# Making the missing halves of the rounded rows of x in the first batch, from the entry buffers, and storing them

**Profiler page.** One profiled execution on the slowest core, in us unless ns is written; L12 is line 12 of the kernel. 1 busy time (PEld: TensorE's weight loads), 2 busy tenths in 40 slices (PEclk: granted clock), 3 DMA queues, 4 the chain that ended last, 5 costly groups with the idle time before them and its releaser, 6 DMA issues. The chain is left out here.

```text
span 1769.6 us, 28246 instructions
## 1 busy us (share of the span) xinstructions
PE 1713.2 (97%) x10536; PEld 1414.9 (80%) x10536; DVE 1169.8 (66%) x1722; ACT 673.3 (38%) x1038; POOL 837.4 (47%) x602
## 2 busy tenths in 40 slices
PE   7999999999999999999999889999999999999996
PEld 6888888888888888888787668887888877888885
DVE  7756675454656555656569776787665448778886
ACT  4333334332422455444552523332334233333342
POOL 4544454544444766656534344444434330355552
PEclk9999999999999999999999899999999999999998
DMA  8999798896998766776777922333333269777876
GB/s 263 334 318 346 253 318 284 287 311 230 339 337 312 245 237 233 258 241 228 247 265 250 312 94 89 109 97 97 97 111 122 79 204 348 247 252 253 285 251 231
DMA packets 216012, 416.47 MB, mean 235 GB/s; under 512 B 24506, under 2 KB 25279, under 8 KB 215876
## 3 DMA queue, kind: packets, MB, share of 16 engines
q1 hardware_dynamic: 200746, 367.51, 61.5%
q10 hardware_dynamic: 15130, 47.15, 7.6%
HBM read 339.05 MB, written 75.51 MB: 234 GB/s over the span
## 5 line engine op out<-in xcount | busy, mean ns | idle before, releaser
L890 POOL TENSOR_TENSOR w_sum<-in_raw,in_raw 128x512 f32<-128x512 f32 x219 | 302.0, 1380 | 290.1 <-PE prj L952 153.1
L952 PE MATMUL prj<-in_hi,w_hi 128*128 128x512 f32 x840 | 328.8, 391 | 9.4 <-DVE w_lo L2247 8.4
L952 PE MATMUL prj<-in_hi,w_lo 128*128 128x512 f32 x840 | 327.6, 390 | 0.0
L952 PE MATMUL prj<-in_lo,w_hi 128*128 128x512 f32 x840 | 327.6, 390 | 0.0
L914 POOL TENSOR_SCALAR w_hi<-w_sum 128x512 fp32r<-128x512 f32 x63 | 102.8, 1631 | 262.3 <-DMA w_sum<-in_w 245.2
L1378 ACT ACTIVATE w_hi<-w_sum 128x512 fp32r<-128x512 f32 x219 | 135.3, 626 | 165.2 <-POOL w_sum L890 161.3
L952 PEld LDWEIGHTS prj<-in_hi,w_hi 128*128 128x128 f32 x840 | 158.0, 188 | 44.2 <-issue 9.4
L907 POOL TENSOR_TENSOR w_lo<-in_raw,w_hi 128x512 fp32r<-128x512 f32 x88 | 120.5, 1374 | 150.0 <-ACT w_hi L1378 150.0
L923 POOL TENSOR_TENSOR raws<-raws 128x512 f32<-128x512 f32 x80 | 111.3, 1394 | 164.4 <-DMA raws<-in_wo 164.2
L952 PEld LDWEIGHTS prj<-in_lo,w_hi 128*128 128x128 f32 x840 | 158.1, 188 | 33.2 <-issue 0.5
L952 PEld LDWEIGHTS prj<-in_hi,w_lo 128*128 128x128 f32 x840 | 158.1, 188 | 32.7
(11 more groups left out here) (187 smaller groups left out, 3021.1 us busy)
## 6 DMA issues: line engine op xcount, KB each, us to landing
in_raw<-in_wi SPq DMA_DIRECT2D x528, 256.0 KB, 4.4
raws<-in_wo SPq DMA_DIRECT2D x184, 256.0 KB, 3.8
arena<-z_scratch ACTq DMA_DIRECT2D x56, 512.0 KB, 4.6
z_scratch<-acc_in SPq DMA_DIRECT2D x88, 256.0 KB, 4.9
y_in<-y_scratch SPq DMA_DIRECT2D x80, 256.0 KB, 4.7
mv_hi<-comb_scratch SPq DMA_DIRECT2D x72, 256.0 KB, 4.6
mv_lo<-comb_scratch SPq DMA_DIRECT2D x72, 256.0 KB, 5.2
w_sum<-in_w SPq DMA_DIRECT2D x60, 256.0 KB, 2.9
```

Source lines behind the costliest of these rows:

```text
L890: nc.gpsimd.tensor_tensor(w_sum[wslot(n)][:], in_raw_buf(a), in_raw_buf(b), ALU.add if sign > 0 else ALU.subtract).then_inc(in_wsum, 1)
L952: last = nc.tensor.matmul(out, wt[wslot(n)][:, i % GRAN, :], mv[j % 2][:, i, :], start=(i == 0 and wt is w_hi and mv is in_hi), stop=(i == ...
```

**Timings so far.**

- time, median of 3 runs: 1774.76 us (1773.87 to 1776.66)
- the profiled execution, its own time: 1771.45 us
- its span in the profile: 1769.6 us
- TensorE (PE) busy: 1713.2 us, 97%
- VectorE (DVE) busy: 1169.8 us, 66%
- ScalarE (ACT) busy: 673.3 us, 38%
- GpSimd (POOL) busy: 837.4 us, 47%
- DMA: 416.47 MB, mean 235 GB/s
- HBM: 339.05 MB read, 75.51 MB written

**Task.**

```python
def hybrid_layer(x, w_in, norm_gain, lb, ..., w_out, cos, sin):
    h = rmsnorm(x, norm_gain)
    proj = einsum('bsd,de->bse', h, w_in)          # S 1024, D 2048, 7552 columns
    aq, af, ai, ag, bq, bk, bv, bg, cq, ck, cv, cg = split_columns(proj)
    ya = hgrn2_group(aq, af, ai, lb, hgrn_gain) * silu(ag)      # 6 heads, gated recurrence
    yb = band_attention_group(bq, bk, bv, rel_bias) * silu(bg)  # 5 heads, band of 9 chunks of 64
    yc = retention_group(cq, ck, cv, cos, sin) * silu(cg)       # 5 heads, chunkwise retention
    y = concatenate([ya, yb, yc])
    return x + einsum('bse,ed->bsd', y, w_out)
# and a last rmsnorm with final_gain; everything float32
```

**Patch.** The 16 entries of the last two products that are made (of seven) load, as the first of their two terms, just those eighths of x that the standard rows lack in split form. After such an entry has served its sum, ScalarE (`pure_high`) and VectorE (`pure_low`) split this term alone, within the entry buffer, and in the next step ScalarE issues two stores of 256 KB each to `comb_scratch` (`store_pure`). These entries move from steps 4 to 11 of their product to the steps 2, 3, 5, 6, 8, 9, 11, 12; their loads stand at v+3 and v+4 of SyncE's program instead of v+2, but for the first two, and a load waits until the stores out of its buffer have landed. `comb_scratch` is laid out anew, so that both halves of a row come in one transfer of 512 KB for the high and one for the low part. The first standard tile waits for these loads alone; the loads of raw x, `h_high` and `h_low` are gone.

```diff
--- before.py
+++ after.py
@@ -198,7 +198,7 @@
 def build(nc, xT, wi, w, wo, gain, lbl, hgain, relb, fgain, ident_d, level_d, rot_d, dec_d, outT):
     y_dram = nc.dram_tensor("y_scratch", (UNITS, P, SEQ), F32, kind="Internal").ap()
     z_dram = nc.dram_tensor("z_scratch", (TO, P, SEQ), F32, kind="Internal").ap()
-    comb_dram = nc.dram_tensor("comb_scratch", (7, HK, 2, P, HALF), F32, kind="Internal").ap()
+    comb_dram = nc.dram_tensor("comb_scratch", (2, HK, P, 9, HALF), F32, kind="Internal").ap()
     rel_dram = nc.dram_tensor("rel_scratch", (B_HEADS, BAND + P), F32, kind="Internal").ap()
 
     with ExitStack() as ctx:
...
@@ -248,6 +249,7 @@
         stage = sb("stage", [P, SEQ])
         x_even = over("x_even", [P, SEQ], part_at)
         x_entry = [x_even, rstd]
+        entry_r = [over("x_even_r", [P, SEQ], part_at, F32R), over("rstd_r", [P, SEQ], rstd_at, F32R)]
         in_raws = [over(f"in_raw{m}", [P, HALF], (at + 15 * row, at + 31 * row, stage_at)[m // 2] + m % 2 * row // 2)
                    for m in range(IN_RAWS)]
         level = sb("level", [P, SMALL, P], I8)
...
@@ -505,12 +507,25 @@
         def in_comb_at(v):
 
             j, p = divmod(v, IN_PAIRS)
+            if j in (4, 5):
+                return [HK * j + PURE_AT.index(p)] if p in PURE_AT else []
             return [HK * j + p - OPEN] if j < 6 and OPEN <= p < OPEN + HK else []
 
-        entry_loads = [[len(in_terms(idx)) for idx in range(e, IN_COMBS, 2)] + [1] * HK for e in range(2)]
+        PURE0 = 4 * HK
+        PURE_AT = [2, 3, 5, 6, 8, 9, 11, 12]
+        ENTRY_USES = IN_COMBS // 2
+
+        entry_loads = [[len(in_terms(idx)) for idx in range(e, IN_COMBS, 2)] for e in range(2)]
+
+        def entry_stores(e, uses):
+            return 2 * len([idx for idx in range(e, 2 * uses, 2) if idx >= PURE0])
+
+        def entry_free(e, uses):
+
+            return 16 * (sum(entry_loads[e][0:uses]) + entry_stores(e, uses))
 
         def entry_count(e, use):
-            return 16 * sum(entry_loads[e][0:use + 1])
+            return 16 * (sum(entry_loads[e][0:use + 1]) + entry_stores(e, use))
 
         SQUARED = [0, 2, 3]
         sum_done = {1: HK + 2 * HK - 1, 0: HK + 3 * HK - 1}
...
@@ -652,6 +662,8 @@
                     sp.wait_ge(ones_ready, 3)
                 if idx >= 2:
                     sp.wait_ge(in_comb_lo, HK + idx - 1)
+                if idx - 2 >= PURE0:
+                    sp.wait_ge(xe_in[e], entry_free(e, idx // 2))
                 if idx - 2 in (23, 31):
                     sp.wait_ge(ss_ready, 1 if idx - 2 == 23 else 2)
                 for n, (kb, sh) in enumerate(in_terms(idx)):
...
@@ -666,10 +678,10 @@
                 elif k == KB - 1:
                     sp.wait_ge(w_split, ALL_GRANULES)
                 sp.wait_ge(x_row_sem(k), X_ROW_FREE)
-                j = k // HK
+                parts = slice(1, 9, 7) if k < HK else slice(0, 3, 2)
                 for n, mv in enumerate((mv_hi, mv_lo)):
-                    sp.dma_start(mv[:, k, half(j)].bitcast(F32), comb_dram[j, k % HK, n]).then_inc(x_row_sem(k), 16)
-                sp.dma_start(x_row(k)[:, half(1 - j)], xT[k][:, half(1 - j)]).then_inc(x_row_sem(k), 16)
+                    sp.dma_start(mv[:, k, :].bitcast(F32).rearrange("p (s t) -> p s t", s=2),
+                                 comb_dram[n, k % HK, :, parts, :]).then_inc(x_row_sem(k), 16)
 
             def store_spill(k):
                 v, p, c = spills[k]
...
@@ -739,7 +751,7 @@
                 spill_at.setdefault(sp_of[0] + 6, []).append(k)
             for v in range(IN_STEPS):
                 for idx in in_comb_at(v):
-                    at_step = max(v + 2, OPEN)
+                    at_step = max(v + (2 if idx < PURE0 + 2 else 3 if idx < PURE0 + HK else 4), OPEN)
                     comb_at[at_step] = comb_at.get(at_step, []) + [idx]
                     store_at.setdefault(v + 4, []).append((idx // HK + 1, idx % HK))
             for i in range(HK):
...
@@ -983,7 +998,7 @@
                     if kk == 0:
                         pe.wait_ge(w_split, q + 1)
                     if g == STD0:
-                        pe.wait_ge(h_lo, at + 1)
+                        pe.wait_ge(x_row_sem(k), X_ROW_FREE + 32)
                     for wt, mv in ((w_hi, mv_hi), (w_hi, mv_lo), (w_lo, mv_hi)):
                         for side in range(2):
                             last = nc.tensor.matmul(
...
@@ -1411,12 +1426,18 @@
                     new = nc.scalar.activation(out, x_entry[e][:, half(0)], ACT.Copy, scale=gain_of(idx, 0))
                 new.then_inc(in_comb_hi, 1)
 
-            def h_high(s):
-                k = H_ROWS[s]
-                other = half(1 - k // HK)
-                act.wait_ge(x_row_sem(k), X_ROW_FREE + 48)
-                nc.scalar.activation(mv_hi[:, k, other], x_row(k)[:, other], ACT.Copy, scale=gain_sb[:, k:k + 1]
-                                     ).then_inc(h_hi, 1)
+            def pure_high(idx):
+
+                e, k = idx % 2, HK * in_terms(idx)[0][0] + idx % HK
+                nc.scalar.activation(entry_r[e][:, half(1)], x_entry[e][:, half(0)], ACT.Copy,
+                                     scale=gain_sb[:, k:k + 1]).then_inc(pure_hi, 1)
+
+            def store_pure(idx):
+
+                e, at = idx % 2, 8 if idx < PURE0 + HK else 0
+                act.wait_ge(pure_lo, idx - PURE0 + 1)
+                for n, part in enumerate((1, 0)):
+                    act.dma_start(comb_dram[n, idx % HK, :, at, :], entry_r[e][:, half(part)].bitcast(F32)).then_inc(xe_in[e], 16)
 
             def in_rms(n, nth):
                 act.wait_ge(ss_ready, nth)
...
@@ -1512,11 +1530,16 @@
             for v in range(IN_STEPS):
                 for idx in in_comb_at(v):
                     in_comb_start(idx)
+                for idx in in_comb_at(v - 1):
+                    if idx >= PURE0:
+                        store_pure(idx)
                 if 2 <= v < IN_STEPS:
                     in_w_high(2 * v + 4)
                     in_w_high(2 * v + 5)
                 for idx in in_comb_at(v):
                     in_comb_high(idx)
+                    if idx >= PURE0:
+                        pure_high(idx)
                 if v == 3 * IN_PAIRS:
                     in_rms(1, 1)
                 if v == 4 * IN_PAIRS:
...
@@ -2024,12 +2048,12 @@
                     dve.wait_ge(rstd_ready, 3)
                 tt(out, out, by, ALU.mult).then_inc(in_scaled, 1)
 
-            def h_low(s):
-                k = H_ROWS[s]
-                other = half(1 - k // HK)
-                dve.wait_ge(h_hi, s + 1)
-                stt(out=mv_lo[:, k, other], in0=x_row(k)[:, other], scalar=gain_sb[:, k:k + 1],
-                    in1=mv_hi[:, k, other].bitcast(F32), op0=ALU.mult, op1=ALU.subtract).then_inc(h_lo, 1)
+            def pure_low(idx):
+
+                e, k = idx % 2, HK * in_terms(idx)[0][0] + idx % HK
+                dve.wait_ge(pure_hi, idx - PURE0 + 1)
+                stt(out=entry_r[e][:, half(0)], in0=x_entry[e][:, half(0)], scalar=gain_sb[:, k:k + 1],
+                    in1=entry_r[e][:, half(1)].bitcast(F32), op0=ALU.mult, op1=ALU.subtract).then_inc(pure_lo, 1)
 
             def tables():
                 dve.wait_ge(const_in, 96)
...
@@ -2155,16 +2179,13 @@
             def a_query(u):
                 silu_finish(a_silu(u), Q, A_DK ** -0.5, Q)
 
-            due = {"step": IN_STEPS + 2 * MID_PAIRS, "row": 0}
+            due = {"step": IN_STEPS + 2 * MID_PAIRS}
 
             def until(slot):
 
                 while due["step"] < ALL_STEPS and 2 * (due["step"] - IN_STEPS) + 2 <= slot:
                     in_accumulate(due["step"])
                     due["step"] += 1
-                while due["row"] < KB and H_DUE[due["row"]] <= slot:
-                    h_low(due["row"])
-                    due["row"] += 1
 
             def a_unit(u):
                 b, (levels_at, _, state_at) = A_AT[u], head_at(u)[0:3]
...
@@ -2276,6 +2299,7 @@
                 if v == 6 * IN_PAIRS + 1:
                     dve.wait_ge(in_comb_lo, HK + IN_COMBS)
                     dve.wait_ge(rstd_ready, 2)
+                    dve.wait_ge(xe_in[1], entry_free(1, ENTRY_USES))
                     nc.vector.tensor_copy(rstd[:], mix[1][:]).then_inc(rstd_ready, 1)
                 in_accumulate(v)
                 for k, sp_of in enumerate(spills):

```

More of the change, by code:

```diff
@@ L239, in build @@
         sq_first = over("sq_first", [P, HK, HALF], arena_at + 12 * row)
+        rstd_at = next_at()
         rstd = sb("rstd", [P, SEQ])
@@ L390, in build @@
         drained = [sem("mix0_drained"), sem("mix1_drained")]
-        h_hi = sem("h_hi")
+        pure_hi = sem("pure_hi")
         ones_ready = sem("ones_ready")
-        h_lo = sem("h_lo")
+        pure_lo = sem("pure_lo")
         ss_ready = sem("ss_ready")
@@ L521, in build @@
         H_ROWS = [GRAN * q + i for q in FIRST_ORDER for i in range(GRAN)]
-        H_DUE = [89, 89, 90, 91, 92, 94, 96, 98, 101, 101, 102, 102, 102, 103, 104, 104]
```

(17 more changed lines are left out.)

**Effect.** Change in run time: +2.8%.

The changed kernel takes 1824.76 us (median of 4 runs, 1819.43 to 1827.47) against 1774.32 us: 1.0281 times the time before, 95% interval 1.0254 to 1.0308. It is slower by 50 us. The profiled execution has a span of 1825.7 us against 1769.6 us. Over the whole span little looks different: TensorE is busy for 1733.4 us instead of 1713.2 us, and the DMA engines move 429.06 MB instead of 416.47 MB. The two stretches must be read on their own.

The account below looks back on a forecast made before the run. Late x rows at the first standard tile were taken as the limit: 6 to 7 us gained there, about 1 us from VectorE, 1 to 2 us lost in the first batch; 6 us less, 1768.8 us, range 1763 to 1776 us.

Parts of the forecast that it names:

- The first batch was to cost 1 to 2 us: First batch: 16 splits, 8 MB of stores and loads one step (5.5 us) later bring weights close to too late; 1 to 2 us lost.
- The strongest way to the slower side: First batch: later entries delay ScalarE's weight rounding, TensorE waits 1 to 2 us at a dozen entries, rows no sooner; 1785 us.
- All ways to a slower kernel together: Whole kernel: slower by over 0.2%, chance 0.15.
- The rows of x as the new limit: First standard tile: split waits go, rows limit; last matmuls begin near 1020 us instead of 1026.6 us, gaining 6 to 7 us.
- 1 us more from VectorE: Around the first standard tile: VectorE, freed of splits, may shrink the mixers' 2.3 us of waits; about 1 us gained.
- The added bytes: Before the first standard tile: 4 MB more loads on a queue saturated at 373 GB/s; the last ten rows end 7 us later.
- The lower clock would stay in the first standard tile: First standard tile: TensorE still waits for rows, now for DMA, so the clock granted at 0.83 and 0.91 stays.

**Why the prediction was wrong.**

**What made the kernel slower.** It is the late place of the entry loads (those of x into the two entry buffers) in SyncE's program, v+3 and v+4 instead of v+2, which holds up the weights of the first batch. With all loads at v+2 again, and all of the change's splits, stores and layout kept, the kernel took 1770.05 us, 0.9987 times the kernel before (0.9972 to 1.0003), where the changed kernel takes 1.0281 times. With only the places of entries and loads moved in the kernel before, it took 1821.93 us, and the first batch ended at 638.1 us, against 641.3 us with the whole change and 584.9 us before. The splits and stores themselves are a small part: with all loads at v+2 the batch ended at 589.4 us, 4.5 us later than before.

**How it does so.** One turn in the changed kernel, read off four timelines (start, length, engine). ScalarE:

```profile
473.30 1.15 ACT L1393 ACTIVATE w_hi<-in_raw 128x512 fp32r<-128x512 f32 x2 [2.49 <-DVE rstd_r L2055]
483.79 0.69 ACT L1405 ACTIVATE mix<-x_even,gain_sb 128x512 f32<-128x512 f32 x1 [9.34 <-DMA x_even<-in_xT]
484.42 1.13 ACT L1393 ACTIVATE w_hi<-in_raw 128x512 fp32r<-128x512 f32 x2
```

GpSimd:

```profile
474.01 2.53 POOL L922 TENSOR_TENSOR w_lo<-in_raw,w_hi 128x512 fp32r<-128x512 f32 x2 [2.23 <-ACT w_hi L1393]
485.11 2.51 POOL L922 TENSOR_TENSOR w_lo<-in_raw,w_hi 128x512 fp32r<-128x512 f32 x2 [8.57 <-ACT w_hi L1393]
```

SyncE's queue:

```profile
475.31 1.59 SPq L654 DMA_DIRECT2D in_raw<-in_wi  x2
476.95 0.94 SPq L689 DMA_DIRECT2D z_scratch<-acc_in  x2
477.98 1.65 SPq L670 DMA_DIRECT2D x_even<-in_xT  x2
486.79 0.33 SPq L705 DMA_DIRECT2D comb_scratch<-in_hi  x1
```

TensorE:

```profile
486.48 0.47 PE L967 MATMUL prj<-in_hi,w_hi 128*128 128x512 f32 x1 [2.61 <-issue]
497.98 0.76 PE L967 MATMUL prj<-in_hi,w_hi 128*128 128x512 f32 x1 [5.78 <-issue]
```

ScalarE rounds two blocks of weights (473.3), GpSimd makes their low parts (474.0), which frees the raw buffers, SyncE refills them (475.3), stores accumulators (477.0), and only then comes to the entry load (478.0), for which ScalarE waits until 483.8. ScalarE stands at this entry for 9.34 us and rounds the next weights behind it (484.4). From 473.3 to 484.4 us is 11.1 us for a step that takes 5.5 us on TensorE, and the next step with an entry takes such a turn too. The profile calls TensorE's waits "issue", since it found no releaser, but the time names one: GpSimd's first low part is ready at 485.11 + 2.51/2 = 486.4 us, and TensorE starts at 486.48 us. The three steps from 470.65 us to 497.98 us, two of them with an entry, take 27.3 us instead of 16.4 us. That what stands ahead of the load counts, and not the late step as such, was tested: with the loads of the last product in the same step, but ahead of its two weight loads (and the operand's store a step later), TensorE's waits in this product fell from 31.2 us to 5.8 us and the kernel took 1789.46 us. That the delay returns to the weights is read from these timelines. The store of the new operand, on which SyncE also waits, was taken for the cause first and isn't: moved one step later by itself it left 1826.59 us.

The Trainium skill, DMA: Bandwidth & Descriptors, Anatomy of one DMA — SWDGE (gpsimd) path, states that the DMA engines wait on no semaphore, and that every such wait is taken by the issuing sequencer before it hands the transfer over. The runs agree for the loads that SyncE issues here: of 40.7 us of TensorE's waits with the store moved, 28.1 us went away by putting the entry loads ahead of the weight loads of the same step, and so ahead of their waits (40.7 - 12.6 us).

**The first batch was to cost 1 to 2 us.** This is the step of the forecast that failed. It said that ScalarE already waits up to 3.5 us for an entry, that a load one step, 5.5 us, later comes close to too late, and stopped there. For the product before the last, where the loads stand at v+3, the wait was near that: ScalarE waited up to 8.7 us, against 3.5 + 5.5 = 9.0 us. Even so TensorE waited three times there, for 6.8 us in all. The last product's loads stand at v+4, which is two steps later and not one, and the forecast priced them alike, without following what the load now stands behind. There the delay isn't added once but feeds back into the weights, for 31.2 us of waits. The lower clock, for which nothing was allowed in the batch, makes up about the other 18 us. The term measured 56.4 us. The work that it named first, 16 splits and 8 MB of stores, has 3.2 to 4.5 us of this: 3.2 us by moving the places alone in the kernel before, 4.5 us by putting the loads back in the changed one.

**The strongest way to the slower side was named, but at 1785 us.** It had the mechanism (late entries hold up ScalarE's weight rounding) and counted a dozen waits of 1 to 2 us, which is 12 to 24 us and so, without any gain at the rows, 1787 to 1799 us rather than 1785 us. There are 11 waits, with a mean of 38.0/11 = 3.5 us. They also cost clock, which this count left out: after the wait of 5.78 us the clock was granted at 0.50 from 497.98 to 502.40 us (its lower level, 1.2 GHz), after that of 2.61 us at 1.00 from 486.48 to 492.00 us. All ways to a slower kernel together got a chance of 0.15, where the program gave more reason: the place of each load in it was known, and so were the things it would wait for.

**The rows of x as the new limit: right, but mis-sized.** The forecast said that the last splits' waits on VectorE, 8.2 us, would go and that the larger rows would limit next, for a gain of 6 to 7 us, and 1 us more from VectorE. The waits for splits went and waits for rows came in their place, 9.2 us, so the tile gained only 1.6 us. The 1 us more does not show: the mixers' waits on VectorE are 2.2 us against 2.3 us before. The last rows were to land 32 us after the tile's first matmul; they are waited for until 1081.8 - 1045.1 = 36.7 us after it, against 38.3 us before. The added bytes were to cost 7 us at a queue taken as full at 373 GB/s. The rate wasn't set too high, for the queue then carried 394 GB/s, but the rows come later still: the last load had been issued 18.4 us after the tile's first matmul and such a load took 5.9 us to land, so 24.3 us, and now its row is waited for until 36.7 us, 12.4 us later. It is issued at 22.5 us, and a 512 KB transfer took a median of 8.5 us (high part) and 9.7 us (low part) to land where 256 KB had taken 5.1 and 5.4 us. Single issues of SyncE for the last row took 2.8 and 3.7 us. How the 5 us beyond the forecast split between the ten last rows and those ahead of them wasn't separated. That the bytes are the limit was tested: with half of each row loaded, and the same number of matmuls, the tile took 28.3 us instead of 41.1 us with no wait for rows and the clock at 1.00 (this leaves half of x out of the standard tiles, so it is a bound and not a version).

**The lower clock would stay in the first standard tile: right.** It was granted at 0.91 and 0.83 in the two stretches of 20 us there, against 0.83 and 0.91 before.

So the change by itself, rid of the late loads, shows no gain that can be told from none (ratio 0.9987, interval 0.9972 to 1.0003): it trades splits that came too late for bytes that come too late. In its profile the first standard tile is 1.8 us shorter than before (41.1 against 42.9 us) and the first batch 4.5 us longer.

**What to carry to other kernels.**

Where one engine issues several streams in program order, a load moved behind a wait inherits that wait; before moving it, follow once around what the wait needs, and if it comes back to the consumer of the load, the price is a round trip for each step and not the length of the shift. Before giving an engine's work to the DMA queue at a place where the queue already carries some 370 GB/s, price the added bytes there. When a wait is taken away and nothing is gained, as with the store here, look at what now waits in its place: a second wait of about the same length may have stood behind it.

**What the runs showed of the hardware.**

- The queue of one core ran at 392 and 394 GB/s over stretches of 20 us, with a DMA share of 1.05 (with the loads at v+2, 1000 to 1020 us; in the changed kernel, 1056 to 1076 us). The Trainium skill, DMA: Bandwidth & Descriptors, Specifications, gives about 358 GB/s as the limit of HBM for a core, as half of what a stack gives two cores, and 435 GB/s as that of the fabric. The stretches of this kernel, which runs on one core, lie above the first figure and below the second.
- In this kernel short gaps cost about half as much again in clock as in waiting: 38.0 us of waits in the first batch came with about 18 us lost at a granted clock of 0.91 and 0.86. With the loads put back 2.2 us of waits were left, and the batch was 4.5 us longer than before.
- An issue on SyncE's queue for the last ten rows took 0.38 to 0.63 us with 256 KB transfers in the kernel before. With 512 KB transfers issued one behind the other at 394 GB/s, from 1054 to 1071 us of the changed kernel, it took 0.55 to 3.7 us.
